# Reordering the tail of the odd mixer: one sigmoid, one round trip, one norm deviation

### Which function is being tuned?

```python
def odd_mixer(h, w_in, ln_g, ln_b, ws, bs, dw, dw_b, cn_g, cn_b, w_out, cconv_ctx):
    z = h @ w_in
    u, vv, ga, gb = jnp.split(z, O_SPLITS, axis=-1)
    u = jax.nn.gelu(u)
    vv = layernorm(jax.nn.gelu(vv), ln_g, ln_b)
    yc = u * spatial_gate(vv, ws, bs)
    g = ga * jax.nn.sigmoid(gb)
    cd, new_cconv = causal_dwconv(g, cconv_ctx, dw)          # width 31
    yd = jax.nn.silu(layernorm(cd + dw_b, cn_g, cn_b))
    y = jnp.concatenate([yc, yd], axis=-1) @ w_out
    return y, vv, new_cconv
...
        x = x + y
        x = x + 0.5 * swiglu(rmsnorm(x, prm['ffn2_g'][l]), ...)
```

### Which lines change?

In ScalarE's order the last sigmoid goes ahead of the issue of part 0's reads, the mean of part 1 comes between these reads and part 0's Silu, and the deviation of norm tile 1 and the squares of tile 2 come ahead of part 2's Silu. In SyncE's order part 2's trip goes ahead of x tiles 3 and 4. No other engine's program changes.

```diff
@@ prog_act, odd_gates
                 gate(1, 4)
                 gate(2, 4)
+                gate(3, 4)
                 for cc in range(4):
                     yd_in(0, cc)
-                gate(3, 4)
+                mean(1)
                 for cc in range(4):
                     silu(0, cc)
@@ prog_act, odd_out
                 x_ready = lambda c, t: ("pres", "yd", c, t)
-                mean(1)
                 for i in range(4):
                     square(1, i)
                 deviation(1)
@@ prog_act, odd_out
                     silu(1, cc)
                 norm_rstd(5, 0)
                 norm_squares(5, 1, x_ready)
+                norm_rstd(5, 1)
+                norm_squares(5, 2, x_ready)
                 for cc in range(4):
                     silu(2, cc)
-                norm_rstd(5, 1)
-                for t in range(2, 5):
+                norm_rstd(5, 2)
+                for t in range(3, 5):
                     norm_tile(5, t, x_ready)
@@ prog_sp
             x_back(1)
             trip(1)
-            for t in (2, 3, 4):
-                x_back(t)
+            x_back(2)
             trip(2)
+            x_back(3)
+            x_back(4)
```

### Where does the old version spend its time?

One profiled execution on the slowest core, in us unless ns is written; L12 is line 12 of the kernel. 1 busy time (PEld: TensorE's weight loads), 2 busy tenths in 40 slices (PEclk: granted clock), 3 DMA queues, 4 the chain that ended last, 5 costly groups with the idle time before them and its releaser, 6 DMA issues.

```text
span 2825.2 us, 46063 instructions; the slowest of 8 cores (2806.1 to 2825.2 us)
## 1 busy us (share of the span) xinstructions
PE 2640.4 (93%) x15670; PEld 1448.1 (51%) x15670; DVE 1300.5 (46%) x2347; ACT 778.9 (28%) x1465; POOL 259.5 (9%) x366
## 2 busy tenths in 40 slices
PE   7999999878889887999999999999999779999998
PEld 3555555434444443555555555555545535555554
DVE  4324244566665775342442624324276643424326
ACT  5110113331556556201011410110253342010113
POOL 1320200014000000000000000000001300000000
PEclk9999999999999998999999999999999989999999
DMA  6531431152221230303213031221473592131213
GB/s 151 87 66 30 71 52 24 9 65 52 38 43 34 29 45 1 49 16 60 35 30 53 8 57 30 46 42 20 76 187 72 105 166 43 22 60 29 36 31 121
DMA packets 116637, 154.85 MB, mean 55 GB/s; under 512 B 49696, under 2 KB 87744, under 8 KB 116400
## 3 DMA queue, kind: packets, MB, share of 16 engines
q0 software_dynamic: 49760, 90.14, 21.8%
q1 hardware_dynamic: 65504, 60.04, 7.8%
q10 hardware_dynamic: 1152, 1.70, 0.3%
HBM read 204.95 MB, written 35.29 MB: 85 GB/s over the span
## 4 chain that ended last, share of the span: by engine, by line
PE 83%; DVE 6%; issue 4%; DMA 4%; ACT 2%; SPq 1%; POOL 0%; ACTq 0%; DVEq 0%; POOLq 0%
PE ps L528 83%; DVE arena L1492 2%; DMA yd_phases<-arena 2%; DVE arena L1297 1%; DMA scs<-arena 1%; DVE xT L1350 1%; DMA xT<-xT_in 0%; DMA cpc<-arena 0%; DVE arena L1400 0%; DVE arena L1458 0%; DMA yT<-arena 0%; ACT arena L1124 0%; DMA arena<-yd_phases 0%; SPq L2099 0%; DVE arena L1497 0%
## 5 line engine op out<-in xcount | busy, mean ns | idle before, releaser
L528 PE MATMUL ps<-arena,poolA 128*128 128x416 bf16 (+1 forms) x8320 | 1481.1, 339 | 28.8 <-DVE arena L1409 21.1
L528 PEld LDWEIGHTS ps<-arena,poolA 128*128 128x128 bf16 x8320 | 813.7, 98 | 678.1 <-issue 52.1
L528 PE MATMUL ps<-arena,poolB 128*128 128x416 bf16 (+3 forms) x4456 | 773.3, 330 | 50.1 <-DVE xT L1350 19.3
L1332 DVE TENSOR_TENSOR arena<-ps,arena 128x416 bf16<-128x416 f32 (+1 forms) x440 | 258.7, 588 | 944.2 <-PE ps L528 944.2
L1013 ACT ACTIVATE arena<-ps 128x416 bf16<-128x416 f32 (+1 forms) x440 | 226.3, 514 | 1415.6 <-PE ps L528 1415.1
L528 PEld LDWEIGHTS ps<-arena,poolB 128*128 128x128 bf16 (+1 forms) x4456 | 412.5, 98 | 394.7 <-issue 91.1
L1321 DVE SCALAR_TENSOR_TENSOR xT<-ps,xT 128x416 f32<-128x416 f32 (+1 forms) x640 | 375.7, 587 | 206.9 <-PE ps L528 206.5
L528 PE MATMUL ps<-arena 128*128 128x512 bf16 (+7 forms) x1408 | 266.7, 303 | 52.4 <-DVE arena L1458 13.7
L1297 DVE SCALAR_TENSOR_TENSOR arena<-xT,pv_sb,arena 128x416 bf16<-128x416 f32 (+3 forms) x280 | 173.2, 650 | 70.0 <-ACT arena L997 67.0
L528 PEld LDWEIGHTS ps<-arena 128*128 128x128 bf16 (+2 forms) x1408 | 115.3, 99 | 162.5 <-issue 129.4
L1832 POOL DMA_DIRECT2D poolA<-wgu x88 | 48.1, 547 | 1588.6 <-PE ps L528 1531.4
(11 more groups left out here) (125 smaller groups left out, 835.3 us busy)
## 6 DMA issues: line engine op xcount, KB each, us to landing
poolA<-wgu POOLq DMA_DIRECT2D x88, 512.0 KB, 6.7
poolB<-wd POOLq DMA_DIRECT2D x88, 256.0 KB, 10.7
xT<-xT_in SPq DMA_DIRECT2D x32, 208.0 KB, 13.9
yT<-arena SPq DMA_DIRECT2D x32, 208.0 KB, 2.0
toeplitz<-arena SPq DMA_DIRECT2D x32, 160.0 KB, 6.6
poolA<-ewa POOLq DMA_DIRECT2D x10, 512.0 KB, 7.8
xT<-toeplitz SPq DMA_DIRECT2D x4, 1280.0 KB, 20.2
x_kept<-xT SPq DMA_DIRECT2D x4, 1248.0 KB, 5.3
```

Source lines behind the costliest of these rows:

```text
L528: return pe.matmul(out, lhsT=lhsT, rhs=rhs, start=start, stop=stop, skip_group_check=True)
L1332: dve.tensor_tensor(out=hT[gi % 2][:, fl, t0:t0 + m], in0=PS[2 + b][:, :m], in1=sg[b][:, :m], op=ALU.mult).then_inc(*sig("h", "h", i, f, t))
```

### What were the times without the change?

| | |
|---|---|
| median of 3 runs | 2825.93 us (lowest 2820.07) |
| profiled execution, its own time | 2826.76 us |
| its span on the slowest core | 2825.2 us (cores 2806.1 to 2825.2) |
| TensorE matmuls | 2640.4 us busy, 93% |
| VectorE, ScalarE, GpSimd | 1300.5, 778.9, 259.5 us busy |
| mean granted TensorE clock, core 0 | 0.979 of full speed |
| the chain that ended last | TensorE 83%, VectorE 6%, issue 4%, DMA 4% |

### What did the forecast say?

The prediction took TensorE, busy for 93% of the span, to bound the kernel. It summed 3 us (first gap) + 19 us (second gap) - 1 us (x tiles) = 21 us off 2826, so 2805 us, between 2799 and 2815.

### What happened to the run time?

The edit hardly moved the run time (-0.44%).

The changed kernel takes 2809.36 us, the median of 5 runs, against 2821.61 us for the kernel before in the same comparison: a ratio of 0.9956 with a 95% interval of 0.994 to 0.9972. That is 12 us faster; 21 us were forecast, and the range of 2799 to 2815 us holds the time.

What follows compares the result with a forecast made beforehand.

Steps and rivals of the forecast that it cites:

- The first gap: TensorE's 10.2 us wait after the last gate projections; moving the sigmoid ahead was given only 3 us of it.
- The second gap: TensorE's 17.5 us wait for VectorE in tile 3 of the output projection; removing it was to save 19 us.
- the last one: Output projection: x tiles 3 and 4 follow some 5 us apart, about when their sums need them; 1 us off.
- two of them go behind it, some 10 us: Two of three 1.2 MB x tiles move behind part 2's trip, which should then land near 2295 to 2300 us.
- The clock: Part of the 19 us in the output projection: 2 us for the lower clock after tile 3's stall.
- The rival that was named: Part 2's trip, bound by small packets, still lands at 2311 us; x tiles 3 and 4 trail it: 2832 us.

### Why was the prediction right, and which of its terms were off?

**The main cause.** TensorE bounds the kernel (93% busy), and the change fills two of its waits. The last sigmoid no longer stands in ScalarE's order behind the eight reads of part 0's trip, with which ScalarE was occupied for 13.4 us (core 0), 3.3 of them issuing and the rest waiting for the writes to land: the stretch from part 0's deviation to part 1's, here called the gate stretch, fell from 43.1 to 37.3 us in the median of the cores. And VectorE is no longer held in tile 3 by a norm deviation that stood behind part 2's Silu: the stretch from there to the last SwiGLU, the output stretch, fell from 90.8 to 82.7 us. Each half alone gave most of its own part: with only the sigmoid and the mean moved the gate stretch was 38.6 us, with only the deviation and part 2's trip moved the output stretch was 84.1 us. Both stretches together fell by 7.1 us with the first half, 8.7 us with the second and 14.2 us with both. The time fell by 12 us (ratio 0.9956).

**Direction and range: right.** 2805 us were forecast within 2799 to 2815, and it was 2809.36. Both gaps had been found where they were, with the engines that ended them. The size was partly luck: one term was too low and the other too high, 3 and 18 us where the stretches gave 5.8 and 8.1, so that 21 us were forecast, 14.2 us came off the stretches and 12 us off the time. One reading was off as well: the prediction has ScalarE issue the reads for 13.4 us, but most of that was waiting for the writes.

**The first gap: sized too low, at 3 us.** The prediction said that the reads of part 0's trip, starting some 3.7 us later, would be bound by the writes before them, and that the wait would mostly turn into one for part 0's Silu. The reads were bound by the writes, as it said: they started later, and in the median of the cores ScalarE was through with them 22.1 us after part 0's deviation in both kernels. The Silu, now behind the mean of part 1, ended later, 29.7 us after that deviation instead of 28.2. But TensorE did not wait for it. What was overlooked is the work that TensorE could put into the wait: the late gate products, part 2's convolution and the sum of part 1. In the kernel before all of it came behind the wait, 9.2 us from 2236.62 to 2245.80 us on core 0. The output projection started 28.5 us after the deviation instead of 34.6, and TensorE's waits for a Silu came to 2.4 us in the whole stage (core 4). The sigmoid's place did it, by the stretch: with the mean of part 1 put back behind the Silu, the gate stretch was 37.3 us all the same.

**The second gap: 19 us less 1 for x, measured 8.1.** On core 0, whose rows the prediction read, it was only 2.5 us (89.4 to 86.9). The step that failed is the last one, that tiles 3 and 4 of x would come back about when their sums need them. Tile 3's matmuls did run through, as forecast, and the trip did land in time: part 2's Silu table was loaded 46.1 us after part 1's deviation instead of 58.2, in the median. But then tile 4 waited 8.7 us on core 4 and 13.6 us on core 0, for VectorE and through it for x tile 3. SyncE comes to that tile only when it has issued the last read of the trip; it landed 11.9 us after its issue, tile 4 after 24.5 us (core 4), with four weight loads of 0.5 MB released by the same trip on the same engines; what share of the delay is theirs was not tried. The prediction's "two of them go behind it, some 10 us" was itself the price: what is put behind the trip is needed by the same tiles. With five sixths of x tiles 3 and 4 left out the output stretch fell from 82.7 to 71.0 us and the kernel took 2802.09 us, which shows the return of x as what held tile 4.

**What each half of the tail was worth.** The prediction needed both, the early deviation to free VectorE and the early trip to feed tile 4. On the chip either was enough: with the x tiles first again 81.8 us and 2810.70 us, with the deviation late again 81.4 us and 2808.37 us, with both changes 82.7 us and 2809.36 us (ratios to the kernel before 0.9959, 0.9956 and 0.9956). Trip and x tiles share 16 DMA engines that are full (busy share 1.04 during the trip, 0.95 during the return of x), and tile 4 needs x tile 3 as well as the trip, so their order only chooses which comes last. The Trainium skill, "DMA: Bandwidth & Descriptors", section "Issuing engines are not separate DMA queues", says that DMAs from any engine end up on the same 16 DMA engines and interleave there; the trace agrees: from 2292 to 2305 us (core 4) transfers of the hardware queue that SyncE issues to took 77.8% of the 16 engines' time and those that GpSimd had issued 17.1%.

**The clock.** The prediction counted 2 us for matmuls at the lower clock after the stall. The stall moved, and with it that cost: tile 4's 64 matmuls took 12.54 us behind the new wait (core 4, granted clock 0.78 of full speed from 2305 to 2312 us), against 11.20 us in the kernel before (core 0, granted clock 1.00 from 2324 to 2334 us).

**The rival that was named.** A slower kernel, because the trip would still land at 2311 us and the x tiles trail it, did not come. Of its mechanism one half was there: on core 4 the trip's first chunk had landed at 2292 us, and the x tiles did trail it, at 2304 and 2318 us.

**From 14.2 us to 12.** The last SwiGLU, from its table load to the end, is 1.1 us longer (median 482.3 against 481.2 us). VectorE still has nearly all of these 17 norm products to do when TensorE enters it, at 2324.54 us:

```profile
2323.34 9.51 DVE L1299 SCALAR_TENSOR_TENSOR arena<-xT,pv_sb,arena 128x416 bf16<-128x416 f32 x17
```

In this line of the changed kernel's timeline (core 4) they end at 2332.85 us, 5.3 us behind the table load, against 3.8 us in the kernel before (core 0). That this is the reason for the 1.1 us is argued, not tried. The rest lies within the interval of the ratio, 8 to 17 us.

### What carries over to other kernels?

An engine that computes and also issues DMAs does both in one order. Where a read has to wait for an earlier write to land, all that stands behind it waits too: here a sigmoid of 0.5 us stood behind 13.4 us, of which the issues themselves were 3.3. Put what others wait for ahead of such reads, and look at what else can fill the wait then, as the gain can exceed the part that ends at the next wait. When two transfers share full DMA engines and the same tile needs both, exchanging them may gain nothing, as it did here; moving fewer bytes did gain, 11.7 us for 2.1 MB. A wait that is taken away is to be followed to the next operand of the same instruction: here VectorE had been held by a deviation, and just behind it stood x.

### What did the runs show of the hardware that was not expected?

- Eight reads of 208 KB, issued as the writes before them landed, were through 22.1 us after part 0's deviation in the median of the cores, whether ScalarE came to them early and stayed 12.3 us (before) or late and stayed 8.0 us (after). Their issues took 3.8 and 3.7 us of that; the last write landed 21.2 and 20.8 us after the deviation. Coming early to reads whose writes had not landed gained nothing.
- Full DMA engines moved very different amounts. During part 2's trip, with 4202 of 4870 packets under 512 bytes, they moved 92 GB/s at a busy share of 1.04; with the x tiles 211 GB/s at 0.95, with 61 of 1580 packets under 512 bytes (core 4). The two stretches also differ in direction, as the trip writes and reads, and no run changed the packet size alone. The Trainium skill, "DMA: Bandwidth & Descriptors", section "Specifications", puts the least size for line rate at 512 bytes; the trace agrees in direction, with a rate 2.3 times lower where most packets are below it.
- Cores with the same program differ in when a transfer lands. In the kernel before, part 2's Silu table was loaded 48.1 and 48.4 us after part 1's deviation on cores 6 and 3, and 56.8 to 61.5 us after it on the other six. Their output stretch was 82.4 and 83.6 us, as with the change, against 89.4 to 95.6 us. Why these two are served earlier was not tried.
